# One kernel, two edits: the output adds of an MLP split in two, and attention scores on 128 rows

## The edit

Two edits that don't touch each other.

The output add of a down step becomes two, one per tile. POOL waits for line 1669 (`c21_done`) and issues the add of tile 1, then the load of the next hidden forms, then waits for line 1673 (`c12_done`) and issues the add of tile 0. The two adds have counters of their own, `top_added` and `low_added`; VectorE waits for the first before line 1663 and for the second before line 1758. POOL's list for the down half is now four loops, each over the eight pairs of output tiles, two steps per turn, where it had one loop of eight steps and straight code around it.

The low part of q gets a buffer of 128 rows per map. POOL clears the half of it that doesn't belong to the map, once per head, and TensorE waits for that (`q_lo_cleared`) before the first score piece; lines 623 and 1413 use the new buffer. `early_q` and `late_row` get 128 rows, with all but the first zero. All score matmuls then go over 128 rows.

```diff
-            q_lo = big_r[:, 1, 0:SEQ]
+            q_lo = big_r[:, 1, 0:2 * SEQ].rearrange("p (m t) -> p m t", m=2)
...
-            late_row, early_q = sa("late_row", [1, P], bf16), sa("early_q", [1, P], bf16)
+            late_row, early_q = sa("late_row", [P, P], bf16), sa("early_q", [P, P], bf16)
...
-                const(nc.gpsimd.memset(early_q[:, 0:64], 1.0))
-                const(nc.gpsimd.memset(late_row[:, 64:128], -BIG))
+                const(nc.gpsimd.memset(early_q[0:1, 0:64], 1.0))
+                const(nc.gpsimd.memset(late_row[0:1, 64:128], -BIG))
...
                     dma_after_waits(k_out[bass.ds(p.v, 1)].rearrange("a p n -> p (a n)"), k_T[:], kv_stored)
+                    nc.gpsimd.memset(q_lo[64:128, 0, :].bitcast(f32), 0.0)
+                    nc.gpsimd.memset(q_lo[0:64, 1, :].bitcast(f32), 0.0).then_inc(q_lo_cleared, 1)
...
-                def down_out(t):
-                    o = t.mod(OUT_PAIRS)
+                def add_tile(t, o, n, ready, added):
+                    pool.wait_ge(ready, (t + (PAIRS + 1)).v)
                     if t.reg is None and t.first == 0:
                         pool.wait_ge(xs_ready, KT)
                     else:
-                        pool.wait_ge(acc_stored, (t * 16).v)
-                    pool.wait_ge(c12_done, (t + (PAIRS + 1)).v)
+                        pool.wait_ge(added, (t * 16).v)
+                    pool.dma_start(yT[:, bass.ds((o * 2 + n).v, 1), :].rearrange("p a t -> p (a t)"),
+                                   cbuf[:, n, :, :].rearrange("p b t -> p (b t)"), accum_op=ALU.add).then_inc(added, 16)
+
+                def down_out(t, first_tile):
+                    o = t + (-first_tile)
+                    add_tile(t, o, 1, c21_done, top_added)
                     if not (t.reg is None and (t.first == 0 or t.first > PAIRS - 3)):
                         load_hidden(t + 1)
-                    pool.dma_start(yT[:, 2 * o:2 * o + 2, :], cbuf[:].rearrange("p a b t -> p a (b t)"),
-                                   accum_op=ALU.add).then_inc(acc_stored, 16)
-
-                down_steps(pool, down_out)
-                pool.wait_ge(acc_stored, 16 * PAIRS)
+                    add_tile(t, o, 0, c12_done, low_added)
+
+                for first_tile in range(0, PAIRS, OUT_PAIRS):
...
+                    with pool.Fori(0, (end - begin) // 2) as i:
+                        for t in range(begin, begin + 2):
+                            down_out(Step(t, 2, i), first_tile)
...
+                pool.wait_ge(top_added, 16 * PAIRS)
+                pool.wait_ge(low_added, 16 * PAIRS)
...
                             if m == 0:
+                                pe.wait_ge(q_lo_cleared, (p + 1).v)
                                 pe.wait_ge(qk_lo, (p + 1).v)
...
-                                nc.tensor.matmul(pp[:, i, 0:n], q_lo[h, i * P:(i + 1) * P], k_split[h, m, 0:n],
+                                nc.tensor.matmul(pp[:, i, 0:n], q_lo[:, m, i * P:(i + 1) * P], k_split[:, m, 0:n],
...
-                            nc.vector.tensor_tensor(q_lo[h, :], q_raw[h, 0:SEQ], q_hi[h, m, :].bitcast(f32), ALU.subtract)
+                            nc.vector.tensor_tensor(q_lo[h, m, :], q_raw[h, 0:SEQ], q_hi[h, m, :].bitcast(f32), ALU.subtract)
...
                     else:
-                        dve.wait_ge(acc_stored, (t * 16).v)
+                        dve.wait_ge(top_added, (t * 16).v)
                     c22(p)
                     wp_lo_part(p, 6)
+                    if not first:
+                        dve.wait_ge(low_added, (t * 16).v)
                     dve.wait_ge(product_done, (p * 7 + 5).v)
                     nc.vector.tensor_copy(cbuf[:, 0, 0, :], bank_y).then_inc(c11_done, 1)
```

More of the change, by code:

```diff
@@ L267, in build @@
             kv_stored, st_stored = sem("kv_stored"), sem("st_stored")
-            qk_hi, qk_lo = sem("qk_hi"), sem("qk_lo")
+            qk_hi, qk_lo, q_lo_cleared = sem("qk_hi"), sem("qk_lo"), sem("q_lo_cleared")
             qk_sq_lo, h_sq_lo, att_sq_lo = sem("qk_sq_lo"), sem("h_sq_lo"), sem("att_sq_lo")
@@ L302, in build @@
             hid_loaded = [sem(f"hid_loaded{i}") for i in range(2)]
-            refill_hi, refill_lo, acc_stored = sem("refill_hi"), sem("refill_lo"), sem("acc_stored")
+            refill_hi, refill_lo, top_added, low_added = sem("refill_hi"), sem("refill_lo"), sem("top_added"), sem("low_added")
             def head_steps(eng, prologue, both):
@@ L532, in load_hidden @@
                         pool.wait_ge(refill_lo, ((t + (-1)) * 3).v)
-                    k = t.first + HALF if t.reg is None else 0
-                    src = (hid_dram[k % PAIRS] if t.reg is None else
-                           hid_dram[bass.ds((t + HALF).v, 1)].rearrange("a p f t -> p (a f) t"))
+                    k = t + (HALF if t.first < PAIRS - HALF else HALF - PAIRS)
+                    src = hid_dram[bass.ds(k.v, 1)].rearrange("a p f t -> p (a f) t")
                     pool.dma_start(hid[:, b, 0:7, :], src).then_inc(hid_loaded[b], 16)
@@ L546, in down_out @@
                     else:
-                        pool.wait_ge(acc_stored, (t * 16).v)
-                    pool.wait_ge(c12_done, (t + (PAIRS + 1)).v)
+                        pool.wait_ge(added, (t * 16).v)
[4 more added lines that the diff above has]
+                    add_tile(t, o, 1, c21_done, top_added)
                     if not (t.reg is None and (t.first == 0 or t.first > PAIRS - 3)):
                         load_hidden(t + 1)
-                    pool.dma_start(yT[:, 2 * o:2 * o + 2, :], cbuf[:].rearrange("p a b t -> p a (b t)"),
-                                   accum_op=ALU.add).then_inc(acc_stored, 16)
-                down_steps(pool, down_out)
-                pool.wait_ge(acc_stored, 16 * PAIRS)
+                    add_tile(t, o, 0, c12_done, low_added)
+                for first_tile in range(0, PAIRS, OUT_PAIRS):
+                    begin = first_tile + (2 if first_tile == 0 else 0)
+                    end = first_tile + OUT_PAIRS - (2 if first_tile >= PAIRS - 2 * OUT_PAIRS else 0)
+                    for t in range(first_tile, begin):
+                        down_out(Step(t), first_tile)
+                    with pool.Fori(0, (end - begin) // 2) as i:
+                        for t in range(begin, begin + 2):
+                            down_out(Step(t, 2, i), first_tile)
+                    for t in range(end, first_tile + OUT_PAIRS):
+                        down_out(Step(t), first_tile)
+                pool.wait_ge(top_added, 16 * PAIRS)
+                pool.wait_ge(low_added, 16 * PAIRS)
             @block.tensor
@@ L617, in piece @@
                                 w = (i + 1) * P
-                                h = slice(64 * m, 64 * m + 64)
                                 n = max(w, 2 * P)
```

## The computation

```python
s = jnp.einsum('bqhcd,bkhcd->bhcqk', q, k) * (ATT_DQK ** -0.5)
s = jnp.where(mask, s, -jnp.inf)        # key_chunk <= q_chunk
p = jax.nn.softmax(s, axis=-1)
a = p[:, :, 0] - lam * p[:, :, 1]
```

```python
hn = rms_norm(x, p['norm2_w'])
x = x + jnp.square(jax.nn.relu(hn @ p['w_up'])) @ p['w_down']   # 2048 -> 8192 -> 2048
```

## The kernel as it stood

| what | value |
|---|---|
| time, median of 3 runs | 2598.28 us (2585.03 to 2601.81) |
| time of the profiled execution | 2599.41 us |
| its span, first to last instruction | 2597.9 us |
| TensorE busy (matmuls) | 2490.0 us, 96% |
| VectorE busy | 1761.8 us, 68% |
| ScalarE busy | 1089.1 us, 42% |
| POOL busy | 315.0 us, 12% |
| moved by DMA | 334.23 MB, 129 GB/s in the mean |
| mean granted TensorE clock | 0.980 of full speed |

### Its profile

The page is one execution under the profiler, slowest core; times in us unless marked ns, Lnnn a source line. Parts: engine busy times, 40 slices in busy tenths (PEclk is TensorE's granted clock), DMA queues, the critical chain, the costliest instruction groups (busy, mean ns, idle before and its releaser), DMA issues.

```text
span 2597.9 us, 49419 instructions
## 1 busy us (share of the span) xinstructions
PE 2490.0 (96%) x18978; PEld 2421.1 (93%) x18978; DVE 1761.8 (68%) x2501; ACT 1089.1 (42%) x1725; POOL 315.0 (12%) x365
## 2 busy tenths in 40 slices
PE   8999999999999999969999999999899999999997
PEld 8999999999999999969999999999899999998997
DVE  6455564655556564468888888888977777777775
ACT  5335343443434443354444444444544443443342
POOL 0100000000000100122222222222100000000000
PEclk9999999999999999989999999999999999999999
DMA  5323323232332332424444444444754555544552
GB/s 170 114 75 109 93 75 99 75 106 74 104 93 75 118 122 87 134 80 143 142 142 142 143 149 142 146 150 149 259 166 143 152 155 168 167 142 148 159 168 73
DMA packets 110788, 334.23 MB, mean 129 GB/s; under 512 B 12328, under 2 KB 19624, under 8 KB 110672
## 3 DMA queue, kind: packets, MB, share of 16 engines
q1 hardware_dynamic: 87920, 222.63, 25.7%
q0 software_dynamic: 21744, 106.60, 14.4%
q10 hardware_dynamic: 1008, 3.43, 0.4%
HBM read 273.51 MB, written 59.09 MB: 128 GB/s over the span
## 4 chain that ended last, share of the span: by engine, by line
PE 71%; DVE 12%; DMA 9%; issue 5%; ACT 2%; SPq 0%; DVEq 0%; ACTq 0%; POOL 0%; POOLq 0%
PE psum L563 35%; PE psum L779 10%; PE psum L781 10%; PE psum L783 10%; DMA wa<-in_wpairs 9%; DVE wp_lo L1570 5%; DVE forms_lo L1730 2%; DVE ws L1591 1%; ACT wp_hi L1065 1%; DVE ws L1587 1%; PE psum L590 1%; PE psum L623 1%; DVE forms_lo L1637 1%; PE psum L621 1%; PE psum L649 1%
## 5 line engine op out<-in xcount | busy, mean ns | idle before, releaser
L779 PE MATMUL psum<-forms_hi,wp_hi 128*128 128x272 f32 x3584 | 1046.3, 292 | 76.3 <-DVE cbuf L1663 45.9
L781 PE MATMUL psum<-forms_lo,wp_hi 128*128 128x272 f32 x3584 | 1045.2, 292 | 0.0
L783 PE MATMUL psum<-forms_hi,wp_lo 128*128 128x272 f32 x3584 | 1043.0, 291 | 0.0
L779 PEld LDWEIGHTS psum<-forms_hi,wp_hi 128*128 128x128 f32 x3584 | 683.9, 191 | 84.0 <-issue 80.9
L783 PEld LDWEIGHTS psum<-forms_hi,wp_lo 128*128 128x128 f32 x3584 | 683.1, 191 | 0.0
L781 PEld LDWEIGHTS psum<-forms_lo,wp_hi 128*128 128x128 f32 x3584 | 682.6, 190 | 0.0
L1065 ACT ACTIVATE wp_hi<-ws 128x1024 fp32r<-128x1024 f32 x256 | 271.2, 1059 | 629.5 <-DVE ws L1587 291.0
L563 PE MATMUL psum<-act_hi,w_hi 128*128 128x272 f32 (+1 forms) x2336 | 499.0, 295 | 17.1 <-DVE act_lo L1244 10.0
L563 PE MATMUL psum<-act_lo,w_hi 128*128 128x272 f32 (+1 forms) x2336 | 489.4, 291 | 0.0
L563 PE MATMUL psum<-act_hi,w_lo 128*128 128x272 f32 (+1 forms) x2336 | 489.0, 291 | 0.0
L563 PEld LDWEIGHTS psum<-act_hi,w_hi 128*128 128x128 f32 (+1 forms) x2336 | 371.8, 191 | 24.6 <-issue 16.6
(11 more groups left out here) (300 smaller groups left out, 2132.2 us busy)
## 6 DMA issues: line engine op xcount, KB each, us to landing
wa<-in_wpairs SPq DMA_DIRECT2D x252, 512.0 KB, 4.2
w_raw<-in_wstream SPq DMA_DIRECT2D x292, 256.0 KB, 2.7
hidden_forms<-hid POOLq DMA_DIRECT2D x32, 952.0 KB, 4.3
hid<-hidden_forms POOLq DMA_DIRECT2D x31, 952.0 KB, 7.2
out_yT<-cbuf POOLq DMA_DIRECT2D x32, 544.0 KB, 10.5
form_raw<-hidden_forms SPq DMA_DIRECT2D x7, 1088.0 KB, 10.2
res<-in_xT POOLq DMA_DIRECT2D x16, 272.0 KB, 5.1
kc_sb<-in_kcT POOLq DMA_DIRECT2D x8, 512.0 KB, 4.4
```

The source lines that it names most:

```text
L779: nc.tensor.matmul(bank, wp_hi[:, w, s], form_hi(i)[:, k, :], start=i < 3 and k == 0, stop=False, skip_group_check=True)
L781: nc.tensor.matmul(bank, wp_hi[:, w, s], form_lo(i)[:, k, :], start=False, stop=False, skip_group_check=True)
L783: last = nc.tensor.matmul(bank, wp_lo[:, w, s], form_hi(i)[:, k, :], start=False, stop=k == HALF - 1, skip_group_check=True)
```

## On the chip

New time over old: 0.9607, so faster.

The changed kernel takes 2491.33 us (median of 4 runs, 2490.97 to 2497.18) against 2596.04 us for the kernel before (4 runs on the same chip, 2585.03 to 2601.81): a ratio of 0.9607, with a 95% interval of 0.9571 to 0.9643. By the ratio that is 102 us less (the medians differ by 104.7), where 99.5 were forecast. The profiled execution after has a span of 2489.4 us and a mean granted clock of 0.992; before it was 2597.9 us and 0.980. The two traces therefore differ by 108.5 us, and those are the microseconds that I place here.

The account below looks back on a forecast made before the run. Bound: TensorE, busy 96%, slowed by score pieces in the heads and by late weight loads in the down half. 28 borders + 19 clock + 51 loop + 1.5 tail = 99.5 us, giving 2499 us; own range 2487 to 2525, 8-in-10 2482 to 2552.

Parts of the forecast that it names:

- Borders: Head stage, 16 score pieces: 128-row matmuls remove changes of tile height, saving 28 us (lower bounds 12 and 0).
- 0.125 us per column block, and the type change costs nothing: Score matmuls: full tiles take 0.125 us per 272 columns, fp32r/bf16 changes are free; piece 1.72 us instead of 3.27.
- Rival (b): Score pieces: borders cost by operand type, so padding does nothing and drops stay; 52.5 us saved, 2546 us; chance 0.10.
- Rival (a): Head stage: clock does not care for rows, the array does; 99.5 - 19 us saved, 2518 us; chance 0.15.
- Loop: Down half: earlier load and split add let A21 land sooner, saving 1.7 us per step, 51 us over 30 steps.
- the 63 us bound: Down half: the step loses 2.11 us against the up half, 63 us over 30 steps, the most the loop can give.
- first come, first served: Down-half rings: transfers move in issue order; load 4.5 us, whole add 4.2, half add 2.1, weight load 1.4.
- Rival (c): Down half: A22 and the upper add take the freed ring time, loop not shortened; 2523 to 2550 us; chance 0.15.
- rival (d): Down half: a half add holds the rings 5.7 us instead of 2.1, step 28.0 us; slower, 2692 us; chance 0.05.
- Tail: End of the kernel: the last add, half as large, saves 0 to 2.3 us, taken as 1.5.
- Costs taken as nothing: Two memsets per head (uncovered 9 us), one more POOL add per step, new loops and waits: all hidden.
- the clock term: Head stage: narrow row counts lower the clock after 11 of 16 score pieces; padding saves 19 us (bounds 0 and 19).

Follow-up runs that it names:

- pad_mask: Kernel before with only the mask product padded to 128 rows, low part of q left on 64: 2573.9 us, ratio 0.9932.
- pad_only: Kernel before with only the 128-row score matmuls, output add unchanged: 2554.42 us, ratio 0.9857.
- pad_early_load: Kernel before with 128-row scores and the hidden load issued after the sixth product, one whole output add per step: 2495.97 us, ratio 0.9624.
- cols_borders: Score pieces on 128 rows alternating 128- and 64-column tiles, low parts and mask left out: piece 1.68 us, no total time given.
- split_late_load: Kernel before with two output adds per step but the hidden load kept behind the last product, scores unpadded: 2567.11 us, ratio 0.9909.
- split_only: Kernel before with only the two output adds and early hidden load, scores unpadded: 2528.85 us, ratio 0.975.
- early_load: Kernel before with only the hidden load issued earlier, after the sixth product; one whole add, scores unpadded: 2530.87 us, ratio 0.9761.
- after_again: The changed kernel itself, run again as yardstick, against the kernel before: 2493.31 us, ratio 0.9612.
- pad_qlo: Kernel before with only the low part of q padded to 128 rows, mask left on one row: 2568.96 us, ratio 0.9911.

## Review

### Why the prediction was right, step by step

**Borders: 28 us forecast, 26.9 measured.** The piece fell by 1.54 us and the matmuls behind it by 0.14; 1.68 x 16 = 26.9. The step "0.125 us per column block, and the type change costs nothing" holds within 0.05 us per change of type (`pad_mask`). Rival (b), borders by operand type, would have left a piece like that of `pad_mask` at the least, and falls.

```profile
448.63 0.51 PE L563 MATMUL psum<-act_hi,w_hi 128*128 128x272 f32 x2 [1.88 <-issue]
```

The other five are in the down half, each within 1.5 us behind the end of a wait of 1.9 to 2.7 us. The place at 449.8 is not the scores': the changed kernel waits 1.72 us at that point of its work and keeps 1.00, while `pad_only` and `pad_early_load`, whose scores are padded, have one such place each, behind waits of 1.78 and 1.84 us. The rule of the Trainium skill that the prediction set against this term (page "TensorE: Matmul & The Clock Gate", section "Why this matters for your kernels": idle gaps between matmuls bring the clock down) is borne out by these six in its direction, though their waits are shorter than the gaps that the section names, and it speaks for empty time as the cause behind the scores too. The prediction took it to mean that padding gives no clock back; the 0.98 and 1.00 of the two stretches above decide that it does. That it is empty time at the borders is argued and not shown: `cols_borders` was to settle it and did not, having no border. Rival (a) falls with the drops.

**Loop: 51 us forecast, 59.9 measured.** The direction and the mechanism were right: A21 comes sooner, VectorE is no longer late, and the step goes down to the 21.2 us that TensorE needs, so the whole loss went (the 63 us bound). What was off is the price of the add within first come, first served. With 2.1 us for a half add that model gave 7.4 us from the issue of A21 to the first sum in the changed kernel, where 7.07 was measured, and that is close. For `split_late_load`, with no early load, taking the half add off the 9.7 us of before leaves 7.6 and a step of 21.0; 8.84 and 22.37 were measured. Half an add is thus worth 0.76 us there and not 2.1, and moving the load ahead about 2.0 (8.84 to 6.87) where the model had 0.2 (7.6 to 7.4). The price of the add was too high and that of moving the load too low, and so the sum came out close, which was luck; why half an add frees so little stays open. Rival (c), A22 and the upper add eat the gain, and rival (d), a half add holds the rings as long as a whole one, both fall: A21 lands in 6.6 us in the mean, not 9 to 14.6. The fixed time per transfer of the Trainium skill (page "DMA: Bandwidth & Descriptors", section "Anatomy of one DMA — SWDGE (gpsimd) path"), which the prediction priced at a landing of 9.4 us, does not show in the loop: `split_only` with two adds lands A21 after 6.10 us, `early_load` with one after 6.36.

**Tail: 1.5 us forecast, 3.7 measured.** The last add lands in 4.3 instead of 5.7 us (1.4), and POOL issues it 0.3 us sooner. From the landing to the last instruction it is 5.7 us instead of 7.7; the reason of these 2 us stays open. It goes with the two adds: the end behind the last product takes 10.6 us in `split_only` and 14.2 in `early_load`. This tail is all that the splitting gives on top of the early load, the 2.7 us between `pad_early_load` and `after_again`.

**Costs taken as nothing** were nothing: the two memsets per head, POOL's second add and its new loops, and the two new waits on VectorE show in no row of waits. Against the 102 us of the timed runs the sum of 99.5 came out close because two misses cancel: the clock gave 10 to 12 of its 19 us, the loop 9 more than its 51.

### What to carry to other kernels

Where two engines' transfers share the rings, look for the largest load that is issued next to an urgent one and move that load to an earlier point. Here that alone gave the whole gain of the loop; halving the smaller transfer alone gave 24 to 26 us (ratio 0.9909), and on top of the early load only the shorter tail. Keep the matmuls of a stretch at one height of tile, padding short ones with zero rows, and count the matmul behind each change of height with it. A term that fits in the sum is not yet a cause: the clock term and the split of the loop's term fitted, and one experiment each took their reasons away. Before two terms are added up, look whether they count the same microseconds, as the clock term did with 0.20 us per drop.

### What the runs showed of the hardware

- The height of a tile (rows of the contraction) makes a border of about 0.2 us in both directions: a 64-row tile (0.31 for 0.12), a 32-row one (0.41 for 0.22 in a pair) and the full tile behind a one-row one (0.31 for 0.12) pay the same; in front of the short mask product it is 0.09. Its width makes none: 64 columns among 128 take 0.12 like their neighbours.
- A 3.41 us run of 64-row matmuls leaves the granted clock at 1.00, while the pieces of before, 3.27 us with twelve changes of height and no gap in the busy columns, were followed by 0.50 in 11 of 16 cases. With eight changes left, in pieces of 2.50 and 2.89 us (`pad_qlo`, `pad_mask`), there was no drop. A visible wait of TensorE of 1.78 to 2.7 us was followed by 0.50 in several places, and waits of 1.80 and 1.91 us in `split_only` and `early_load` were not.
- With a 952 KB load on POOL's queue issued before them, two weight loads of SP's queue moved 0.05 MB in 4 us while POOL's queue moved 0.95; with an accumulating add of 544 KB issued 1.1 us before A21 and the load 4.1 us earlier still, it was 0.23 against 0.54. A21 landed after 8.6 us in the first case, 6.4 in the second and 3.5 in the up half.
- Four kernels with the same score code had from 5 to 11 drops of the clock behind their 16 score pieces in the profiled execution, so a saving read from one of them (16.8 us here) can be well above what the timed runs give (10 to 12).
